# Expert weights on one Trainium2 core: which rows the first and the last ring slots of an expert stage hold

### What is the reference?

```python
def expert_block(args):
    xblk, e = args
    return (jax.nn.silu(xblk @ w1[e]) * (xblk @ w3[e])) @ w2[e]   # [T,1024]x[1024,f], twice; [T,f]x[f,1024]
```

### What does the change do?

The first two slots of a stage (gate weights of round 0) and the down slots of its last round each hold rows of all four experts, in runs of 4 KB. TensorE takes a slot whole, for all four experts, and frees it by itself. In the last round eight warm-up matmuls stand between every two down slots. The first two slots of a stage cover all of the gate weights of round 0 in a narrow stage and half of them in a wide one.

```diff
+def across(fn, g, i):
+    down = moe_slots(fn) - fn // P
+    if g == 0 and i < 2:
+        return 0, 0, i
+    if g == ROUNDS - 1 and i >= down:
+        return 2, (i - down) // 2, (i - down) % 2
+    return None
 ...
         def whole_sync(sp, ph, g):
+                slot_free(sp, q)
+                if across(ph.fn, g, i):
+                    w, half, u = across(ph.fn, g, i)
+                    src = names[w][g * SIDE:(g + 1) * SIDE].rearrange("j (h p u r) f -> h u p j (r f)", h=ph.fn // FN1, p=P, u=2)[half, u]
+                    sp.dma_start(slot(q).rearrange("p (j f) -> p j f", j=SIDE), src).then_inc(full[at[q].slot], FILL)
+                    continue
                 w, j, half = run_parts(ph.fn, i)[0]
                 src = names[w][g * SIDE + j:g * SIDE + j + 2].rearrange("j (h p r) f -> h p j (r f)", h=ph.fn // FN1, p=P)[half]
-                slot_free(sp, q)
                 sp.dma_start(slot(q).rearrange("p (j f) -> p j f", j=2), src).then_inc(full[at[q].slot], FILL)
 ...
+        def across_up_tensor(fn, rows, s0, bank, wait_full, free, slot_of, n):
+            for k in range(n):
+                if k % rows == 0:
+                    wait_full(s0 + k // rows)
+                held = slot_of(s0 + k // rows).rearrange("p (j r f) -> p j r f", j=SIDE, r=rows)
+                for j in range(SIDE):
+                    last = nc.tensor.matmul(bank[j * CAP:(j + 1) * CAP, :], m_xg[:, k, j * CAP:(j + 1) * CAP],
+                                            held[:, j, k % rows, :], start=(k == 0), stop=(k == KC - 1))
+                if k % rows == rows - 1:
+                    last.then_inc(*free)
 ...
         def whole_up_tensor(pe, ph, g, wait_full, free, slot_of, hbank):
 # narrow
+                    if across(fn, g, 2 * m):
+                        across_up_tensor(fn, KC // 2, 0, hbank[m], wait_full, free, slot_of, KC)
+                        continue
 # wide
+                    if across(fn, g, s0):
+                        across_up_tensor(fn, KC // 4, s0, hbank[m], wait_full, free, slot_of, KC // 2)
+                        continue
 ...
         def whole_down_tensor(pe, ph, g, wait_full, free, slot_of):
+            if g == ROUNDS - 1:
+                for c in range(n_down):
+                    if c:
+                        warm_tensor(pe, pb[:, 1, :], 8)
+                    wait_full(n_up + c)
+                    held = slot_of(n_up + c).rearrange("p (j f) -> p j f", j=SIDE)
+                    for h in range(2):
+                        for j in range(SIDE):
+                            last = nc.tensor.matmul(pa[j * CAP:(j + 1) * CAP, h, :], m_ht[:, c, j * CAP:(j + 1) * CAP],
+                                                    held[:, j, h * 512:(h + 1) * 512], start=(c == 0), stop=(c == n_down - 1))
+                    last.then_inc(*free)
+                return
             for c in range(n_down):
 ...
-                            if g == ROUNDS - 1 and j:
-                                warm_tensor(pe, pb[:, 1, :], 10)
                             wait_full(i)
```

### What did one profiled run look like?

How to read it: one execution, slowest core, us unless ns; L and a number is a source line. 1 busy time by engine, 2 the same in 40 slices (tenths; PEclk the granted TensorE clock), 3 DMA queues, 4 the chain that set the end, 5 groups by cost and what they waited for, 6 DMA issues and landing times.

```text
span 1942.9 us, 23298 instructions
## 1 busy us (share of the span) xinstructions
PE 1547.8 (80%) x10236; PEld 749.9 (39%) x10236; DVE 424.6 (22%) x944; ACT 248.7 (13%) x531; POOL 86.5 (4%) x142
## 2 busy tenths in 40 slices
PE   7898777899888788999977677776798777576676
PEld 4654434764454344444522122221354222122222
DVE  3341111226331112464500000000043000000001
ACT  0310000126221011155100000000011000000000
POOL 1100000101100000112100000000000000000000
PEclk9999989999999899999998888888899888878888
DMA  7559999869869999299499999999986999999996
GB/s 283 220 217 404 423 423 423 298 225 388 314 270 410 413 421 419 94 363 399 191 403 424 423 424 423 424 424 424 423 328 269 424 424 424 424 423 424 424 423 268
DMA packets 122894, 711.11 MB, mean 366 GB/s; under 512 B 8376, under 2 KB 13480, under 8 KB 49056
## 3 DMA queue, kind: packets, MB, share of 16 engines
q1 hardware_dynamic: 116368, 697.14, 87.7%
q0 software_dynamic: 4320, 9.78, 1.4%
q10 hardware_dynamic: 2096, 2.57, 0.5%
HBM read 708.17 MB, written 1.05 MB: 365 GB/s over the span
## 4 chain that ended last, share of the span: by engine, by line
PE 46%; DMA 42%; DVE 5%; SPq 3%; ACT 2%; issue 2%; POOL 0%; DVEq 0%; ACTq 0%; PEldq 0%; POOLq 0%
DMA ring<-in_moe_w 22%; DMA ring<-in_moe_w_down 9%; PE pa L757 7%; PE pb L740 6%; DMA work<-in_moe_w 5%; PE pa L775 4%; PE acc L819 3%; PE pb L725 3%; DMA ring<-in_moe_w_up 3%; PE acc L1314 3%; PE acc L1319 3%; SPq L681 2%; PE acc L1059 2%; PE acc L1233 2%; DMA mod<-in_moe_w 2%
## 5 line engine op out<-in xcount | busy, mean ns | idle before, releaser
L740 PE MATMUL pb<-ring,XT 128*32 128x512 f32 x1488 | 274.7, 702 | 91.2 <-DMA ring<-in_moe_w 82.4
L757 PE MATMUL pa<-ring,work 128*32 128x512 f32 x1056 | 220.2, 754 | 75.7 <-DMA ring<-in_moe_w 43.9
L740 PEld LDWEIGHTS pb<-ring,XT 128*32 128x32 f32 x1488 | 64.5, 125 | 255.5 <-issue 124.7
L819 PE MATMUL acc<-XT,work 128*128 128x512 f32 x256 | 118.4, 605 | 35.2 <-DVE XT L875 22.4
L865 DVE TENSOR_TENSOR work<-work,pb 128x256 f32<-128x256 f32 (+1 forms) x32 | 17.8, 555 | 574.3 <-PE pb L740 433.7
L775 PE MATMUL pa<-work,HM 128*128 128x128 f32 x1024 | 128.4, 287 | 18.2 <-issue 18.2
L775 PEld LDWEIGHTS pa<-work,HM 128*128 128x128 f32 x1024 | 126.8, 203 | 33.0 <-issue 33.0
L740 PE MATMUL pb<-work,XT 128*32 128x512 f32 x480 | 112.0, 688 | 26.5 <-DMA work<-in_moe_w 26.5
L757 PEld LDWEIGHTS pa<-ring,work 128*32 128x32 f32 x1056 | 48.5, 132 | 200.8 <-issue 88.9
L725 PE MATMUL pb<-ring,XT 128*32 128x256 f32 x1728 | 111.7, 385 | 11.8 <-DMA ring<-in_moe_w_up 7.3
L757 PE MATMUL pa<-work 128*32 128x512 f32 x384 | 86.3, 747 | 22.0 <-DMA work<-in_moe_w 13.2
(11 more groups left out here) (404 smaller groups left out, 1741.5 us busy)
## 6 DMA issues: line engine op xcount, KB each, us to landing
ring<-in_moe_w SPq DMA_DIRECT2D x135, 2048.0 KB
work<-in_moe_w SPq DMA_DIRECT2D x46, 2048.0 KB
ring<-in_moe_w_up SPq DMA_DIRECT2D x28, 2048.0 KB
ring<-in_moe_w_gate SPq DMA_DIRECT2D x26, 2048.0 KB
ring<-in_moe_w_down SPq DMA_DIRECT2D x24, 2048.0 KB
ring<-in_w_mod SPq DMA_DIRECT2D x48, 1024.0 KB
mod<-in_moe_w SPq DMA_DIRECT2D x11, 2048.0 KB
work<-in_moe_w_down SPq DMA_DIRECT2D x8, 2048.0 KB
```

The lines of the kernel that those rows point to most:

```text
L740: last = nc.tensor.matmul(hbank[m][j * CAP:(j + 1) * CAP, :], m_xg[:, k, j * CAP:(j + 1) * CAP], slot_of(s0 + j // 2)[:, at:at + fn], star ...
L757: last = nc.tensor.matmul(pa[j * CAP:(j + 1) * CAP, h, :], m_ht[:, c, j * CAP:(j + 1) * CAP], slot_of(i)[:, at:at + 512], start=(c == 0), ...
L819: last = nc.tensor.matmul(acc[:, tt, h * 512:(h + 1) * 512], m_pwt[:, tt * P:(tt + 1) * P], m_yg[:, 4 * h:4 * h + 4, :], start=False, stop ...
```

### What were the times without the change?

| | |
|---|---|
| time, median of 3 runs | 1939.9 us (1939.42 to 1945.66) |
| the profiled execution | 1944.58 us, its span 1942.9 us |
| TensorE matmul busy | 1547.8 us, 80% of the span |
| VectorE, ScalarE, GpSimd busy | 424.6, 248.7, 86.5 us |
| bytes moved | 711.11 MB in 122894 packets, mean 366 GB/s |
| packets under 8 KB | 49056 |
| chain that ended last | PE 46%, DMA 42% |
| mean granted TensorE clock | 0.918 of full speed |

### What happened to the run time?

The kernel needs nearly the same time, 0.29% less.

| | before | changed |
|---|---|---|
| time, median | 1943.35 us (20 runs, 1939.42 to 1945.75) | 1937.1 us (20 runs, 1933.39 to 1942.55) |
| ratio | | 0.9971, 95% interval 0.9964 to 0.9979 |
| span of the profiled execution | 1942.9 us | 1935.5 us |

The ratio is 5.6 us of saving (0.0029 x 1943.35); the two medians lie 6.25 us apart. In 20 runs the kernel before has a median 3.45 us above that of its first three runs.

The account below looks back on a forecast made before the run. The prediction took the expert stages to be bound by weight loads at 424 GB/s, 4.95 us a slot. Its terms, -7.1 - 3.2 + 1 + 1 = -8.3 us, gave 1931.6 us, with a range of 1925 to 1937 us.

Parts of the forecast that it names:

- The earlier restart: Start of each of four stages: loads restart 1.79 or 1.75 us sooner, carrying to the stage's end, 7.1 us saved.
- The tail of stage 1: End of the first stage: no saving, since the next loads already keep the queue busy and the mixer waits for them.
- extra warm-ups: End of the third stage: three groups of 8 replace two of 10, 8 instructions more, about 1 us lost.
- The tails of stages 2 and 4: End of these stages: 16 instructions instead of 28 wait for the last slot, 1.6 us saved each, 3.2 us together.
- The price of 4 KB runs: 12 slots of the last rounds: twice the packets, 1 to 2% on their rate, 0.1 us each, about 1 us lost.
- The rival of the forecast: 4 KB slots move at 347 GB/s, 6.05 instead of 4.95 us, 13.2 us over 12 slots; time ends at 1943.8 us.

### Why was the prediction right in direction and too high in size?

The forecast was 8.3 us of saving, 1931.6 us, from 1939.9; measured are 1937.1 us, from 1943.35, and 5.6 us of saving by the ratio. The range ended at 1937.0 us, 0.1 us below the measured time. Of the 5.5 us between 1931.6 and 1937.1, 3.45 us lie in the starting point, the median of only three runs, and 2.0 us in the sum (2.7 us by the ratio).

**The main cause of the measured gain** is both parts of the change together: the loads restart 1.7 us earlier after the first slot is free, and behind the last slot of a stage TensorE has 16 matmul instructions instead of 28 (1.9 us instead of 3.65 us). Together they make stages 3 and 4 shorter by 3.0 and 2.8 us (2.2 and 1.0 us in a second profile) and stage 2 by 1.4 us (1.5), and bring the first query matmul of the mixer behind stage 1 forward by 0.8 us (0.7).

**The earlier restart (right) was to carry to the end of all four stages, 7.1 us, "as the loads are the limit from there on" (wrong).** This step failed.

- In stage 2 it is worth nothing: only six ring places stay in use there, and the loads soon wait for TensorE to free round 1's gate part. Idle time there grew from 1.4 to 3.1 us, by just what the restart had won, and with only the first two slots changed the stage took 210.86 us, against 210.82 us before.
- In stage 4 the loads were the limit only up to the last up slot, which came 1.5 us sooner. The stage then ended on TensorE's own work, in which three groups of warm-up matmuls of 2.0 us each stand: 22.0 us after that slot in one profile, 23.9 us in the other, with 5.2 and 9.0 us of them at the lower clock level. The stage was 2.8 and 1.0 us shorter, where the forecast had about 3 us.
- In stages 1 and 3 it did arrive. The first query matmul behind stage 1 came 0.6 to 1.9 us sooner with the first slots changed and the down slots not, 1.7 to 2.0 us with both changed. Stage 3, with the down slots changed, took 439.9 to 440.9 us with the earlier restart and 442.3 to 443.7 us without it.

**The tail of stage 1 was put at zero (too kind).** With the new tail the stage ends 1.2 to 1.7 us sooner, but the mixer then waits 2.1 to 2.3 us for its own weights, and its first matmuls can fall to the lower clock level. With the tail left out of stage 1 alone, the query matmuls started 240.30 us after the stage's start, with it 241.55 us on the same chip. Over all pairs of profiles it costs 0.3 to 1.6 us; in time the two kernels can't be told apart (ratios 0.9978 and 0.9982).

**The third stage was to lose 1 us to its extra warm-ups (right alone, wrong together).** With the down slots changed and the first slots not, it took 443.6 or 443.7 us in two of three profiles (442.3 us in the third), against 442.9 us before: TensorE was late and the warm-ups stood on its path. With the first slots changed as well, TensorE begins the down part 2.9 us sooner, the load comes last, and the stage takes 439.9 us. The parts don't add: with the first slots alone changed the time did not move (ratio 1.0005), with the down slots alone it rose (1.0017, and 1.003 on a second chip), with both it fell (0.9971, and 0.9982). The forecast priced each part by itself.

**The tails of stages 2 and 4, 1.6 us each (right in size):** 1.2 to 1.7 us in stage 2 in five of six profiles that have the new tail there (0.4 us in the sixth, in which TensorE came late to the last slot and did not wait for it), 1.2 to 1.5 us in stage 4 with only the down slots changed.

**The price of 4 KB runs, 0.1 us a slot (right).** A stretch near the end of stage 4, in the kernel before with 8 KB packets and in the changed one with 4 KB packets (the last figure is GB/s, the one before it the busy share of the DMA engines):

```profile
1905.00:1915.00 10.00, 7.82 (x43) 2.63 (x43) 1.38 (x2) 0.00 (x0) 0.00 (x0) 0.83 1.01 424
```

```profile
1905.00:1915.00 10.00, 8.35 (x68) 4.62 (x65) 1.38 (x2) 0.00 (x0) 0.00 (x0) 1.00 1.02 415
```

So 4 KB packets go 2% slower, which is 0.1 us on a slot of 4.95 us. The 87 slots that stage 4 loads after the restart took 434.35 to 434.63 us in the three profiles with 8 KB packets alone and 434.63 to 435.00 us in the seven with four slots in 4 KB packets, 0.09 us a slot by the means. The rival of the forecast, 4 KB slots at 347 GB/s (6.04 us each; the forecast wrote 6.05), did not come: in the stretch with that rate all packets of weights were the mixer's, of 1 KB. The Trainium skill, "DMA: Bandwidth & Descriptors", section Specifications, gives 512 B as the least transfer for full line rate. The measurement differs and decides: packets of 1 KB moved at 347 GB/s, of 4 KB at 415 and of 8 KB at 424.

**What was not in the forecast's sum: the clock in the mixers.** The three mixers took 483.4 to 484.8 us with 13.7 us at the lower level, 488.1 to 490.8 us with 30.7 us. The changed kernel's two profiles had 23.9 and 13.7 us of it, the one before 17.1 us; between the first two the mixers differ by 4.6 us. The Trainium skill, "TensorE: Matmul & The Clock Gate", Part 1, says that the clock is set by how busy the array has been lately. This case agrees in that the first mixer's first matmuls were at the lower level in three of the five profiles in which they had waited 2.1 to 2.3 us for a load, and in none of the five in which they had not.

**What stays open:** one profile of each kernel can't say how much of a median is such clock time. With only the first two slots changed, the profiled execution took 1941.19 us and the median is 1945.05 us; why the median did not fall is not shown. The kernels with only the down slots changed, in stages 2 to 4 (0.9991) and in all four (1.003), lie 7 us apart on one chip, of which stage 1 explains about 1.4 us by the trace; their profiled spans differ by 2.0 us. That the changed kernel has less of such time than the one with only the down slots changed is seen in the profiles, and what makes it so was not isolated. No run had fewer warm-ups in stage 4, where they now stand on the path, so whether they cost more there than they save is not known.

### What carries over to other kernels?

Before an earlier restart of a stream is counted to the end of a stage, follow it to the next place where the ring is full: there it may only make the idle stretch longer. Then look at the end again, since a stage whose loads come sooner may end on the engine's own work, warm-ups included. Before a shorter tail is counted, ask what the next stage's first instruction waits for. And price two changes that meet at one place together, since each may be worth nothing until the other has moved the last wait to where it helps.

### What did the runs show of the hardware?

- One execution in which TensorE had 3.4 us at the lower clock level on a tail of 28 matmul instructions lost 1.8 us there (5.35 instead of 3.58 us), as much as the whole change wins at that place.
- The load stream hardly varies: the bytes of the 87 slots of stage 3 had moved 431.5 to 431.9 us after the restart in all ten profiles, whatever the clock did. The three mixers together varied by 7.5 us.
- Packets of 4 KB moved at 415 GB/s and packets of 8 KB at 424 GB/s, both with the DMA engines busy throughout; a stretch of 1 KB packets reached 347 GB/s.
- Ten profiles of the third mixer fell into steps: 74.3 us with no time at the lower level, 76.3 and 77.3 us with 6.8 us of it, 78.7 us with 10.2 us.
